# scale2 as four blocks on TensorE, and gate2's sum moved forward with homes of its own

### Which function is being tuned?

```python
mod = jax.nn.silu(c) @ w_ada + b_ada          # (8, 1024) @ (1024, 6144)
shift1, scale1, gate1, shift2, scale2, gate2 = split(mod, 6)
h = rms_norm(x, norm1_pre) * (1 + scale1) + shift1
z = h @ w_in                                   # 1536 columns
y_a = spatial_gating(z[..., :1024])            # gMLP, chunks of 128
y_b = multiscale_pool(z[..., 1024:])
x = x + gate1 * rms_norm(concat(y_a, y_b) @ w_out, norm1_post)
h = rms_norm(x, norm2_pre) * (1 + scale2) + shift2
f = square(relu(h @ w_fc1)) @ w_fc2            # 1024 -> 4096 -> 1024
x = x + gate2 * rms_norm(f, norm2_post)
```

### Which lines change?

scale2 leaves `LATE` and becomes four more `pe_ada` blocks, n = 12 to 15, placed on TensorE between steps 8, 10, 11 and 15 of the first mixer; VectorE copies their four rows out instead of adding eight pieces. shift2 is the one chunk whose sum is still needed before the first MLP. gate2's first four pieces get homes 8 and 9, which are now all of `fc2buf`, its last four homes 2 and 3; every piece has a home once. Its bias row is added on VectorE to the first piece (`dve_gate2_bias`) and no longer by fp32 matmuls. VectorE sums the first four pieces behind step 15 of the first mixer and the last four at jp = 1. The fc2 slabs 0 to 3 therefore wait for those pieces: slabs 0 and 1 for `d_unit` 11, slabs 2 and 3 for `d_unit` 13. The first two loads of w_fc1 wait for `p_ada` 16 and go out ahead of the slabs, the third stands behind slabs 2 and 3, the fourth still waits for gate2's sum. The load of x for tile 2 no longer waits.

```diff
--- before.py
+++ after.py
@@ -21,10 +21,10 @@
 NCV = 40 + 64 + 32 + 4
 G1, SH1, G2, SH2 = 32, 0, 40, 16
-ADA = (4, 5, 6, 7, 0, 1, 2, 3, 8, 9, 10, 11)
+ADA = (4, 5, 6, 7, 0, 1, 2, 3, 8, 9, 10, 11, 16, 17, 18, 19)
 NB = len(ADA)
-LATE = (4, 3, 5)
+LATE = (3, 5)
 CH_COL = {0: 0, 1: 8, 3: 16, 4: 24}
 MB = (6, 7)
 FB = (4, 5)
...
...
@@ -83,8 +83,8 @@
     wzT_d = dt_in("wzT", [128, 4096])
     psb_d = dt_in("psb", [128, 512])
     bada_d = dt_in("bada", [1, 2048])
-    wada_d = dt_in("wada", [128, 8 * 3072])
-    wadb_d = dt_in("wadb", [128, 8 * 3072])
+    wada_d = dt_in("wada", [128, 8 * 4096])
+    wadb_d = dt_in("wadb", [128, 8 * 2048])
     win_d = dt_in("w_in", [128, 8 * 1024])
     wout_d = dt_in("w_out", [128, 8 * 1024])
     fc1_d = dt_in("w_fc1", [128, 4 * 8 * 1024])
@@ -154,32 +154,29 @@
         scv = sm[:, c_sc:c_sc + 8]
         wzT = hP[:].rearrange("p a k t -> p (a k t)").rearrange("p (g d) -> p g d", g=4)
         wada_v = wada_d.rearrange("p (b k c) -> p b k c", b=NB, k=8)
-        wadb_v = wadb_d.rearrange("p (v j x) -> p v j x", v=3, j=4)
+        wadb_v = wadb_d.rearrange("p (v j x) -> p v j x", v=2, j=4)
         win_v = win_d.rearrange("p (k n) -> p k n", k=8)
         fc1_v = fc1_d.rearrange("p (c x) -> p c x", c=4)
         fc1_flat = fc1_sb[:].rearrange("p c k n -> p (c k n)")
         scb = rl[:].rearrange("p a c -> p (a c)").rearrange("p (k m) -> p k m", k=8)
-        def bada_row(gate):
-            if gate == 0:
-                return fc2buf[0:1, 2, :, :].rearrange("p j n -> p (j n)").bitcast(F32)
-            return xb[0:1, 2, 1024:2048]
+        bada_row = tmp[0:1, :, :].rearrange("p a c -> p (a c)")
+        bada_row2 = gp2[0:1, :]
         mrow = pt[0:1, :, 0:256]
         def home8(slot):
-            if slot == 8:
-                return xb[:, 2, :]
+            if slot >= 8:
+                return fc2buf[:, 2 * slot - 16:2 * slot - 14, :, :].rearrange("p a j n -> p (a j n)").bitcast(F32)
             return fc1_flat[:, slot * 4096:(slot + 1) * 4096].bitcast(F32)
         def wa_stage(n):
             return home8(n % 8).rearrange("p (k c) -> p k c", c=256)
-        PAIR_HOME = ((4, 5, 6, 7), (0, 1, 2, 3), (8, 2, 3, 2))
+        PAIR_HOME = ((0, 1, 2, 3), (8, 9, 2, 3))
         def unit(v, k):
             return home8(PAIR_HOME[v][k // 2])[:, (k % 2) * 1024:(k % 2 + 1) * 1024]
@@ -187,7 +184,7 @@
         def home_loads(slot, v, j):
             first = len([n for n in range(NB) if n % 8 == slot])
-            return first + len([1 for a in range(3) for b in range(4) if (a, b) <= (v, j) and PAIR_HOME[a][b] == slot])
+            return first + len([1 for a in range(2) for b in range(4) if (a, b) <= (v, j) and PAIR_HOME[a][b] == slot])
         def ada_bank(n):
             return (4, 5)[n % 2] if n < 10 else (2, 3)[n % 2]
@@ -197,7 +194,7 @@
         def rows_upto(n):
-            return min(n, 8)
+            return min(n, 8) + max(n - 12, 0)
         def fc1_home(c):
             return (c + 2) % 4
@@ -258,8 +255,6 @@
         def sp_x_load(e, i):
             if i >= 3:
                 e.wait_ge(S["st_x%d" % (i % 3)], 32 * (i // 3))
-            elif i == 2:
-                e.wait_ge(S["p_red"], 3)
             e.dma_start(out=xb[:, i % 3, :].rearrange("p (s d) -> p s d", s=2),
                         in_=rows2(x_d, i)).then_inc(S["l_x%d" % (i % 3)], 16)
@@ -271,10 +266,10 @@
         def sp_late(e, v, j):
             slot = PAIR_HOME[v][j]
-            if v < 2:
-                e.wait_ge(S["p_ada"], slot + 1 + (8 if v == 1 else 0))
-            elif j > 0:
-                e.wait_ge(S["d_unit"], (14, 16, 20)[j - 1])
+            if v == 0:
+                e.wait_ge(S["p_ada"], slot + 9)
+            elif slot < 8:
+                e.wait_ge(S["d_unit"], 2 * slot + 2)
             e.dma_start(out=home8(slot), in_=wadb_v[:, v, j, :]).then_inc(S["l_wa%d" % slot], 16)
         def sync_program(e):
@@ -289,19 +284,19 @@
             for n in range(3, 8):
                 sp_ada(e, n)
             e.dma_start(out=Bt[:].rearrange("p h t -> p (h t)"), in_=bspb_d[:, :]).then_inc(S["l_bt"], 16)
-            e.dma_start(out=bada_row(0), in_=bada_d[:, 0:1024]).then_inc(S["l_ba0"], 16)
+            e.dma_start(out=bada_row, in_=bada_d[:, 0:1024]).then_inc(S["l_ba0"], 16)
+            e.dma_start(out=bada_row2, in_=bada_d[:, 1024:2048]).then_inc(S["l_ba1"], 16)
             e.dma_start(out=gp1[:], in_=n1pb_d[:, :]).then_inc(S["l_g1"], 16)
             for n in range(8, NB):
                 sp_ada(e, n)
-            for v in range(2):
-                for j in range(4):
-                    sp_late(e, v, j)
+            for j in range(4):
+                sp_late(e, 0, j)
             sp_x_load(e, 1)
+            for j in range(4):
+                sp_late(e, 1, j)
+            sp_x_load(e, 2)
+            e.wait_ge(S["d_gb"], 1)
             e.dma_start(out=gp2[:], in_=n2pb_d[:, :]).then_inc(S["l_g2"], 16)
-            for j in range(4):
-                sp_late(e, 2, j)
-            e.wait_ge(S["d_unit"], 18)
-            e.dma_start(out=bada_row(1), in_=bada_d[:, 1024:2048]).then_inc(S["l_ba1"], 16)
             for i in range(NT):
                 for jp in range(16):
                     n = 16 * i + jp
@@ -310,7 +305,7 @@
                     sp_write_back(e, n)
                     if jp in (3, 4) and i > 0:
                         sp_store(e, i - 1, jp - 3)
-                    if jp == 6 and i + 2 < NT:
+                    if jp == 6 and i > 0 and i + 2 < NT:
                         sp_x_load(e, i + 2)
                 sp_slab(e, 16 * i + 18)
                 sp_slab(e, 16 * i + 19)
@@ -324,17 +319,17 @@
             if G >= 16 * NT or not from_host(G):
                 return
             slab_free(e, G)
-            if G == 2:
+            if G < 4:
+                e.wait_ge(S["d_unit"], 11 if G < 2 else 13)
+            e.dma_start(out=fc2buf[:, G % 4, :, :], in_=slab_rows(fc2_d, G % 16)).then_inc(S["f2p%d" % (G % 4)], 16)
+        def pool_fc1(e, c):
+            if c < 2:
                 e.wait_ge(S["p_ada"], NB)
-            e.dma_start(out=fc2buf[:, G % 4, :, :], in_=slab_rows(fc2_d, G % 16)).then_inc(S["f2p%d" % (G % 4)], 16)
-        def pool_fc1(e, c):
-            if c < 3:
-                e.wait_ge(S["p_red"], 1 if c < 2 else 2)
             else:
-                e.wait_ge(S["d_unit"], 24)
+                e.wait_ge(S["p_red"], c - 1)
             e.dma_start(out=fc1_sb[:, fc1_home(c), :, :].rearrange("p k n -> p (k n)"),
                         in_=fc1_v[:, c, :]).then_inc(S["l_fc1_%d" % c], 16)
@@ -361,15 +356,11 @@
                             in_=win_v[:, hh * 4:(hh + 1) * 4, :]).then_inc(S["l_win%d" % hh], 16)
             e.wait_ge(S["p_ada"], 7)
             e.dma_start(out=w_out_sb[:], in_=wout_d.rearrange("p (k n) -> p k n", k=8)).then_inc(S["l_wout"], 16)
-            e.wait_ge(S["p_ada"], NB - 1)
-            for G in range(2):
-                pool_slab(e, G)
             pool_mix(e, 0, 8)
             pool_fc1(e, 0)
             pool_fc1(e, 1)
-            pool_slab(e, 2)
-            pool_slab(e, 3)
-            pool_fc1(e, 2)
+            pool_slab(e, 0)
+            pool_slab(e, 1)
             for i in range(NT):
                 for jp in range(16):
                     n = 16 * i + jp
@@ -380,6 +371,10 @@
                                     op=ALU.mult).then_inc(S["g_hid"], 1)
                     if jp >= 2:
                         pool_slab(e, n + 2)
+                    elif n == 1:
+                        pool_slab(e, 2)
+                        pool_slab(e, 3)
+                        pool_fc1(e, 2)
                     if n == 3:
                         pool_fc1(e, 3)
                     if i + 1 < NT:
@@ -477,7 +472,11 @@
             bank = ada_bank(n)
             e.wait_ge(S["l_wa%d" % (n % 8)], 16 * (n // 8 + 1))
-            if n >= 10:
+            if n >= 14:
+                e.wait_ge(S["d_row"], n - 5)
+            elif n >= 12:
+                e.wait_ge(S["d_gp"], n - 9)
+            elif n >= 10:
                 e.wait_ge(S["d_fold"], 32)
             elif n >= 2:
@@ -487,7 +486,7 @@
                 for k in range(8):
                     e.matmul(ps[:, bank, 0:256], lhsT=scb[:, k, :], rhs=wa_stage(n)[:, k, :], start=(k == 0), stop=False)
                 e.wait_ge(S["l_ba0"], 16)
-                e.matmul(ps[:, bank, 0:256], lhsT=ones[0:1, :], rhs=bada_row(0)[:, at:at + 256],
+                e.matmul(ps[:, bank, 0:256], lhsT=ones[0:1, :], rhs=bada_row[:, at:at + 256],
                          start=False, stop=True).then_inc(S["p_ada"], 1)
                 return
             for k in range(8):
@@ -509,19 +508,20 @@
         def pe_late(e, v):
             e.wait_ge(S["d_unit"], 8 * v + 8)
-            acc = unit(v, 0)
-            if v < 2:
+            acc = unit(v, 0 if v == 0 else 7)
+            if v == 0:
                 e.wait_ge(S["d_mc"], 1)
                 col0 = CH_COL[LATE[v]]
```

(86 more changed lines are left out.)

### Where does the old version spend its time?

The page is one execution under the profiler, slowest core; times in us unless marked ns, Lnnn a source line. Parts: engine busy times, 40 slices in busy tenths (PEclk is TensorE's granted clock), DMA queues, the critical chain, the costliest instruction groups (busy, mean ns, idle before and its releaser), DMA issues.

```text
span 1383.8 us, 26778 instructions; the slowest of 8 cores (1374.2 to 1383.8 us)
## 1 busy us (share of the span) xinstructions
PE 1289.6 (93%) x8738; PEld 859.2 (62%) x8882; DVE 715.0 (52%) x1909; ACT 514.3 (37%) x1123; POOL 357.9 (26%) x360
## 2 busy tenths in 40 slices
PE   5893479999999999999999999999999999999996
PEld 1462246666767676766667676767676766767674
DVE  1357323646546564646474655556465646455421
ACT  0111212535344343425253534434352535353321
POOL 1010113443333323222222222232222222222231
PEclk9885668999999999999999999999999999999998
DMA  9999985899979686644445453535354443544353
GB/s 224 292 282 236 203 168 77 142 174 150 190 153 197 129 196 147 189 123 142 148 122 165 126 153 122 168 108 164 118 173 126 140 153 120 157 135 121 118 176 105
DMA packets 89755, 219.03 MB, mean 158 GB/s; under 512 B 5906, under 2 KB 6162, under 8 KB 85780
## 3 DMA queue, kind: packets, MB, share of 16 engines
q1 hardware_dynamic: 72180, 174.16, 41.2%
q0 software_dynamic: 17440, 43.16, 21.5%
HBM read 235.29 MB, written 25.17 MB: 188 GB/s over the span
## 4 chain that ended last, share of the span: by engine, by line
PE 90%; DMA 4%; DVE 3%; issue 2%; ACT 0%; SPq 0%; DVEq 0%; POOL 0%; ACTq 0%; POOLq 0%
PE ps L593 32%; PE ps L472 31%; PE ps L452 8%; PE ps L426 4%; PE ps L416 4%; PE ps L432 4%; DMA fc_sb<-wada 2%; PE ps L401 2%; PE ps L494 1%; DMA fc_sb<-wadb 1%; PE ps L488 1%; DVE fc_sb L905 1%; DMA fc2buf<-w_fc 1%; PE ps L440 1%; DVE xb L905 1%
## 5 line engine op out<-in xcount | busy, mean ns | idle before, releaser
L593 PE MATMUL ps<-hP,fc_sb 128*128 128x256 bf16 x4096 | 489.9, 275 | 4.2 <-ACT hP L618 4.2
L379 POOL TENSOR_TENSOR hid<-rl 128x512 bf16<-128x512 f32 x256 | 273.6, 1069 | 794.2 <-ACT rl L708 788.7
L472 PE MATMUL ps<-fc2buf,hid 128*128 128x512 bf16 x1936 | 468.3, 381 | 7.2 <-POOL hid L379 0.8
L593 PEld LDWEIGHTS ps<-hP,fc_sb 128*128 128x128 bf16 x4096 | 402.3, 99 | 92.3 <-issue 7.0
L472 PEld LDWEIGHTS ps<-fc2buf,hid 128*128 128x128 bf16 x2048 | 200.5, 98 | 194.0 <-issue 9.3
L708 ACT ACTIVATE rl<-ps 128x512 f32<-128x512 f32 x256 | 153.5, 600 | 389.3 <-PE ps L593 386.5
L452 PE MATMUL ps<-w_out_sb,yT 128*128 128x512 bf16 x496 | 118.3, 388 | 8.4 <-DVE tmp L860 7.4
L618 ACT ACTIVATE hP<-ps,mc 128x128 bf16<-128x128 bf16 x256 | 92.9, 467 | 60.8 <-PE ps L401 51.2
L452 PEld LDWEIGHTS ps<-w_out_sb,yT 128*128 128x128 bf16 x512 | 50.7, 99 | 70.9 <-issue 14.3
L673 ACT ACTIVATE junk<-ps 128x512 bf16<-128x512 f32 x64 | 38.2, 597 | 145.4 <-PE ps L452 145.4
L757 DVE TENSOR_SCALAR hP<-ps,mc 128x128 bf16<-128x128 bf16 x256 | 67.5, 336 | 44.1 <-PE ps L401 43.0
(11 more groups left out here) (95 smaller groups left out, 1007.5 us busy)
## 6 DMA issues: line engine op xcount, KB each, us to landing
fc2buf<-fc2s SPq DMA_DIRECT2D x200, 512.0 KB, 4.4
fc2buf<-w_fc POOLq DMA_DIRECT2D x56, 512.0 KB, 8.0
xb<-x SPq DMA_DIRECT2D x16, 1024.0 KB, 8.0
out<-xb SPq DMA_DIRECT2D x32, 512.0 KB, 6.5
fc_sb<-wada SPq DMA_DIRECT2D x12, 1024.0 KB, 38.0
fc_sb<-wadb SPq DMA_DIRECT2D x11, 1024.0 KB, 21.9
fc_sb<-w_fc POOLq DMA_DIRECT2D x4, 2048.0 KB, 24.7
fc2s<-fc2buf SPq DMA_DIRECT2D x16, 512.0 KB, 7.5
```

The costliest lines, as they stand in the source:

```text
L379: e.tensor_tensor(out=hid[:, jp % 3, :], in0=rl[:, jp % 2, :], in1=rl[:, jp % 2, :], op=ALU.mult).then_inc(S["g_hid"], 1)
L472: ins = e.matmul(ps[:, 2 * s + hf, :], lhsT=hid[:, jp % 3, jj * T + s * 128:jj * T + (s + 1) * 128], rhs=fc2buf[:, sl, jj, hf * 512:(hf + ...
L593: ins = e.matmul(ps[:, FB[jp % 2], jj * T:(jj + 1) * T], lhsT=fc1_sb[:, fc1_home(jp // 4), k, (j % 8) * 128:(j % 8 + 1) * 128], rhs=h2T[:, ...
```

### How long did it take before?

| what | before |
|---|---|
| measured time, median of 3 runs | 1386.11 us (1384.62 to 1386.65) |
| profiled execution | 1385.53 us |
| its span, slowest core | 1383.8 us (all cores 1374.2 to 1383.8) |
| TensorE busy (matmul) | 1289.6 us, 93% of the span |
| VectorE / ScalarE / GpSimd busy | 715.0 / 514.3 / 357.9 us |
| chain that ended last | PE 90%, DMA 4%, DVE 3%, issue 2% |

### What was expected?

Two stretches between 98 and 190 us, where TensorE idles for scale2's sum and gate2's last piece, were taken to set the end. 1386.1 - 17.5 + 3 = 1371.6 us; predicted 1372 us, range 1363 to 1381.

### Did it help?

The kernel now needs 0.56% less time.

The kernel with the change takes 1378.94 us (median; 1377.58 us the lowest) beside 1386.38 us before on the same chip: ratio 0.9944, 95% interval 0.9931 to 0.9958, 7.4 us faster. The forecast was 1372 us.

What follows compares the result with a forecast made beforehand.

Steps and rivals of the forecast that it cites:

- VectorE's block of scale2 goes: First stretch, before w_out's second half: VectorE's 9.62 us adding scale2's pieces goes, where TensorE idled 7.42 us.
- 14.2 us of matmuls come: First stretch: four scale2 matmul blocks of 3.54 us each come to TensorE, three before or between w_out and its evictions.
- the first fc1 matmul stays near 143 us: Start of the first MLP: the first fc1 matmul was expected near 143 us, unchanged within 2 us.
- The DMA engines are busy throughout: Weight transfers in the second stretch: the DMA engines were taken to be busy throughout.
- w_fc1's loads issued near 122 us end near 159 us: Ahead of fc2 slab 0: w_fc1 loads, which took up to 36.9 us to land, delay its issue to near 147 us.
- slab 0 ends the wait at 161 us: First fc2 step: a new wait for fc2 slab 0, from about 151 to 161 us.
- gate2's sum is ready near 163 us: Second stretch: gate2's pieces land by about 160 us, as nothing is loaded twice, and their sum is ready near 163 us.
- its matmuls take 4 us: Second stretch on TensorE: half of gate2's fp32 matmuls are gone, leaving 4 us instead of 8.0.
- all done near 172 us: End of gate2's matmuls: near 172 us instead of 189.5, 17 us gained.
- 3 us are given back: First MLP: w_fc1's third load leaves some 18 us later and holds up slabs queued behind it, costing 3 us.
- The way in which it could have become slower: First MLP: late slabs and w_fc1's third and fourth loads in one queue cost TensorE 20 us more, 1389 us; slower: chance 0.06.

### Why the forecast had the direction right and the size too large

The main cause of the gain: gate2's pieces of w_ada no longer wait for each other's homes (the 1 MB places that they are loaded to). Before, TensorE idled 24.30 us for gate2's last piece and spent 8.0 us on its matmuls, to 189.5 us; after, it is done with them at 177.7 us. With this half of the change alone the kernel was 14.2 us faster (ratio 0.9900) where all cores had the full clock, and 13.0 us (0.9916) where some had not. With scale2's half alone, at full clock, nothing moved (1.0002).

The main cause of the missing 7 us: a pause in the weight transfers of ten microseconds, which the prediction did not have. w_fc1's first load waits for all four of scale2's matmul blocks. Some cores, among them the slowest, are granted only 0.81 of TensorE's clock from 71 to 231 us; there the blocks end at 126 us, the load leaves at 126.5 us, and the DMA engines stand still from 117 to 127 us (share 0.03). From then to 219 us they are full (0.96 to 147 us, then 1.03 and 1.04), and TensorE waits three times for slabs of w_fc2 (12.24, 2.14 and 2.90 us). Letting that load go after the second block filled the pause and took 1372.5 us beside 1379.1 us for the change on the same chip: 7.1 us less on the mean core at the lower clock, 1.4 us on the mean core at full clock, where the pause is short. With it the cores at the lower clock end 14.5 us before those of the kernel before, so the lower clock does not by itself take the gain away. Without scale2's half, gate2's half alone took 1372.8 us on that chip: on the slowest core, scale2's half as placed cost some 6 us.

Point by point:

- "VectorE's block of scale2 goes, 14.2 us of matmuls come, the first fc1 matmul stays near 143 us." This missed by 4.5 us. The 3.54 us of a block were read at 40 to 62 us, where the clock is full; where the new blocks stand, the row of gate1's blocks (4.38 us for the same columns, at 83 us) was the one to use. They took 4.29 to 4.36 us, 3.0 us more for the four; the small matmuls that turn their rows into columns, not in the sum, took another 1.2 us before the last block's end. The first fc1 matmul came at 147.6 us. On a core at full clock it came at 137.0 us, as before (137.6 us). The later start did not cost in itself: with w_fc1's first load early it came at 147.8 us, and the kernel still took 1372.5 us.
- "The DMA engines are busy throughout; w_fc1's loads issued near 122 us end near 159 us, slab 0 ends the wait at 161 us." This is the step that failed. From 117 to 127 us the DMA share was 0.03, the loads left at 126.5 us, and slab 0 was there at 167.4 us: a wait of 12.2 us instead of the 10 forecast, and begun 4.5 us later. The waits in the diff gave the pause: w_fc1's first load waits for the fourth block, though the homes it needs are read by the second. With that wait moved, slab 0 was there at 159.0 us.
- "gate2's sum is ready near 163 us, its matmuls take 4 us, all done near 172 us." It was ready at 167.1 us, but its matmuls stand behind the fc2 steps that waited for slab 0 and began at 175.45 us. They took 2.1 us, not 4: the two that are left took 4.1 us before, after 24 us of idleness, at a granted clock of 0.50 (1.2 GHz); now they run right behind other matmuls, at 0.81. That ratio of clocks would make 2.5 us (an estimate); what took off the rest is not shown. This miss of 1.9 us happened to work in the forecast's favour. Done at 177.7 us: 11.8 us gained, not 17.5.
- "3 us are given back by w_fc1's third load and the slabs behind it." The right mechanism, 4.7 us in size (11.8 us gained up to there less 7.1 us at the end), and in the trace two waits for slabs, 2.14 and 2.90 us. The third load left at 162.8 us instead of 139.5, 23 us later and not 18. With half of that load left out, cores at the lower clock ended 4 to 5 us earlier. What limits the first MLP is the rate of the transfers: freeing slabs 0 and 1 took away the wait for slab 0 and gained nothing beside kernels that kept it (1366.1 against 1364.4 us, same chip). The Trainium skill, "DMA: Bandwidth & Descriptors", section "Issuing engines are not separate DMA queues", says that transfers started by different engines end up on the same 16 DMA engines and interleave. The trace agrees: from 127 to 219 us GpSimd's queue had 89.1% and SyncE's 12.6% of the same 16 engines, which leaves nothing free.
- The sum: 11.8 us gained, 4.7 given back, 7.1 us on the slowest core's span (1383.8 to 1376.7 us), and 7.4 us in the medians. The forecast was 14.4 us. On the chip where the kernels ran side by side, cores at full clock gained 11.9 us on the mean, those at the lower clock 7.4 us, and the metric is the slowest core, nearly always one of the latter.
- The way in which it could have become slower, 20 us of waits for slabs and w_fc1's third and fourth loads, did not come: after gate2's matmuls the waits for slabs were 5.0 us, and none for w_fc1.

Open: with all cores at full clock the change was seen in one execution only (1370.9 us, beside 1378.1 to 1379.7 us of before in such executions on that chip), so how much of its value there the short pauses of single cores take is not settled. The sign is that it is as much as at the lower clock: in that execution the two cores whose loads of w_fc1 left by 117.0 us ended at 1360 us, the six whose loads left up to 1.2 us later at 1364.5 to 1369.2 us. With the load early, on the chip with all cores at full clock, all eight ended at 1359.7 to 1362.6 us and the kernel took 1364.45 us. Why about one microsecond of issue makes five or more at the end is open as well.

### What carries over to other kernels?

Price work that moves to TensorE by the rows of the stretch where it goes, on the slowest core, at the clock granted there. When a load waits for the last of several steps, ask when its own home is free: a wait on the second block instead of the fourth was worth 6.6 us, nearly as much again as the whole change. Where the transfers are full behind a wait, removing the wait only moves it; look at the DMA share ahead of it for the time that can be had.

### What did the runs show of the hardware?

Beside the two levels of 1.2 and 2.4 GHz the granted clock has a stage of 0.81 here. It begins at about 71 us, after TensorE had been busy nearly without a break since 40 us, and ends near 231 us (core 0 before: 1.00 from 66 to 71 us, 0.82 from 71 to 76, again 0.82 from 226 to 231 and 1.00 from 231 to 236); from 260 to 600 us all eight cores, all dense, are granted 1.00. It takes neighbouring cores in pairs (0 and 1 before, 2 and 3 in another execution of the change, while the others of the same die stayed at full clock), other pairs from run to run, and on one chip none in any compared run: the kernel before took 1378.6 us there. On the others it took 1386 us in most executions, and 1378.1 to 1379.7 us in the four without that stage. The Trainium skill, "TensorE: Matmul & The Clock Gate", section "Seeing it yourself", tells of a peak-current limiter that takes a whole die to 13/16 of the clock once three of its cores run dense matmuls, and holds it as long as the load lasts. The figure agrees (0.81; 32 matmuls of w_in in 4.38 us instead of 3.66). Two things do not agree, that the whole die takes part and that it lasts, and here the measurement decides.
